# A hybrid transformer block on 8 cores: masks and tables made on the chip, own tokens added by TensorE, the down projection in parts of 384 and 128 columns

### What is the reference?

```
xn = rmsnorm(x) ; proj = xn @ w_in            # q, f, v, g of HGRN2; small latents; mq; three gates
o_a = hgrn2(q, f, v) -> rmsnorm * silu(g)     # linear recurrence, chunks of 64 tokens
o_b = sparse attention: index scores -> top 128 of the causal keys -> softmax over latents
o_c = cross attention to 256 memory tokens
merged = gate0*(o_a @ w0) + gate1*(o_b @ w1) + gate2*(o_c @ w2)
h = x + merged @ w_out
h = h + relu(rmsnorm(h) @ w_up)**2 @ w_down   # 1024 -> 4096 -> 1024
out = rmsnorm(h)
```

### What does the change do?

Five inputs are no longer loaded: the identity, the level masks, the causal mask, the rotary table of the own tokens, and the own tokens in rows.

- GpSimd counts 0 to 511 along the columns (`count_up`) at its start. VectorE compares it with new columns of `col` (15 more, so 54 instead of 39): identity, steps, the level masks as differences of steps, and the causal mask, all on 128 partitions, in six instructions put ahead of its first `w_lo`. ScalarE's two mask copies go.
- The rotary table of the own tokens is copied from the first 64 rows of the keys' table by ScalarE, twice.
- ScalarE copies the own tokens out of `xr` into `x_own`, ahead of its sm splits; TensorE adds them to the `out` banks by matmuls with the identity; VectorE's addition of `xo` becomes a copy out of the bank.
- The `down` banks hold 384 and 128 columns. The last group's four units hold 128 columns each, three for the left bank and one for the right, and the last unit comes as 768 KB and 256 KB.
- The ring has ten slots instead of nine; the memory comes from a smaller reserve (`dynamic_dma_scratch_size=1024`) and tiles that share it less.

```
+DOWN_PARTS = (("left", 0, 3 * P), ("right", 3 * P, N))
-SLOTS = 9
+SLOTS = 10
...
+def first_part(n, units):
+    width = WIDTH_OF.get(units[n][0][0], UNIT)
+    return width // 2 if units[n][0] == ("sm", 0, 0) else width * 3 // 4 if n == len(units) - 1 else 0
...
-                if step == ("sm", 1, 0):
-                    sp.dma_start(ident, const).then_inc(ident_in, 16)
-                    sp.dma_start(rq[:], rope_q).then_inc(rq_in, 16)
-                if step == ("hv", 0, 0):
-                    full(sp, ("ms",))
-                    sp.dma_start(causal[0:Q, :], mask).then_inc(masks_in, 16)
-                    sp.dma_start(lmask[0:Q, :], levmask).then_inc(lmask_in, 16)
-                if at == 0 and step == ("out",):
-                    sp.wait_ge(bias_made, 1)
-                    sp.dma_start(xo[:], xown).then_inc(xo_in, 16)
...
+            pool.iota(count_up[:], [[1, T]], base=0, channel_multiplier=0, allow_small_or_imprecise_dtypes=True).then_inc(
+                counted_up, 1)
...
+            def own_tokens(key, right):
+                for kk in range(right * HP, KT, 4):
+                    for n in range(HP):
+                        side, c = kk // 4, n * P
+                        pe.matmul(bank_of(key)[side * Q:(side + 1) * Q, c:c + P], x_own[:, kk + n, :], ident, start=n == 0,
+                                  stop=False)
...
-                            right, k0 = n // 2, n % 2 * 4
-                            key = ("down", SIDES[right])
-                            for kk in range(4):
-                                if n == UNITS_OF["down"] - 1 and kk < 2:
+                            right = n == UNITS_OF["down"] - 1
+                            key, c = ("down", SIDES[right]), 0 if right else n * P
+                            for kk in range(KT):
+                                if right and kk < 6:
...
+            act.activation(x_own[:], xr[:, :, 0:Q], ACT.Copy).then_inc(x_own_made, 1)
...
+            act.wait_ge(rows_in, 32)
+            for side in range(2):
+                act.activation(rq[side * Q:(side + 1) * Q, :], rk[0:Q, 0, :], ACT.Copy).then_inc(rq_made, 1)
...
+            dve.wait_ge(counted_up, 1)
+            column = lambda at: col[:, at:at + 1]
+            own_count = count_up[:, 0:Q]
+            dve.tensor_scalar(ident, count_up[:, 0:P], column(V_ROW), None, ALU.is_equal).then_inc(ident_made, 1)
+            dve.tensor_tensor(steps[:], own_count.unsqueeze(1).to_broadcast([P, 2 * NL, Q]),
+                              col[:, V_LEVELS:V_LEVELS + 2 * NL].unsqueeze(2).to_broadcast([P, 2 * NL, Q]),
+                              ALU.is_ge).then_inc(steps_made, 1)
+            dve.tensor_scalar(lmask[:, NL * Q:(NL + 1) * Q], own_count, column(V_OWN), None, ALU.is_equal).then_inc(masks_made, 1)
+            dve.tensor_scalar(causal[:, 0:Q], own_count, column(V_OWN), NEG, ALU.is_gt, ALU.mult).then_inc(masks_made, 1)
+            dve.tensor_scalar(causal[:, Q:T], count_up[:, Q:T], column(V_FROM), NEG, ALU.is_lt, ALU.mult).then_inc(masks_made, 1)
+            dve.wait_ge(steps_made, 1)
+            dve.tensor_tensor(lmask[:, 0:NL * Q].rearrange("p (n t) -> p n t", t=Q), steps[:, 0:NL, :], steps[:, NL:2 * NL, :],
+                              ALU.subtract).then_inc(masks_made, 1)
...
-                dve.wait_ge(xo_in, 16)
-                take(dve.tensor_tensor(h1[:, cs], xo[:, cs], bank_of(key)[:, 0:N // 2], ALU.add), key)
+                take(dve.tensor_copy(h1[:, cs], bank_of(key)[:, 0:N // 2]), key)
...
-    nc = bacc.Bacc("TRN2", target_bir_lowering=False, num_devices=CORES)
+    nc = bacc.Bacc("TRN2", target_bir_lowering=False, num_devices=CORES, dynamic_dma_scratch_size=1024)
```

More of the change, by code:

```diff
@@ L209, in split_table, with hybrid_block @@
     return halves
-def hybrid_block(nc, x, xown, mem, stream, w_uk, wuv, const, rope_k, rope_q, levmask, mask, cols, rows, final_rows, out):
+def hybrid_block(nc, x, mem, stream, w_uk, wuv, rope_k, cols, rows, final_rows, out):
     f32, r32 = mybir.dt.float32, mybir.dt.float32r
@@ L686, in packed_by_halves @@
                     free(key)
+                    if first:
+                        first(key, right)
                     for n in range(units):
@@ L696, in packed_by_halves @@
                                 last = pe.matmul(bank_of(key)[side * Q:(side + 1) * Q, 0:hw], lhs(2 * n + kk), w[:, ws:ws + hw],
-                                                 start=n == 0 and kk == 0, stop=n == units - 1 and kk == 1)
+                                                 start=not first and n == 0 and kk == 0, stop=n == units - 1 and kk == 1)
                         if right:
@@ L1041, in _ @@
                                 for side in range(2):
-                                    ws = (kk * 2 + side) * hw
-                                    last = pe.matmul(bank_of(key)[side * Q:(side + 1) * Q, 0:hw], of_rows(uT[:, g, :], k0 + kk),
-                                                     w[:, ws:ws + hw], start=False, stop=k0 + kk == KT - 1)
+                                    ws = (kk * 2 + side) * P
+                                    last = pe.matmul(bank_of(key)[side * Q:(side + 1) * Q, c:c + P], of_rows(uT[:, g, :], kk),
+                                                     w[:, ws:ws + P], start=False, stop=kk == KT - 1 and n >= UNITS_OF["down"] - 2)
                         else:
@@ L1570, in _ @@
             full(dve, ("fin",))
-            for right, side in enumerate(SIDES):
-                key, cs = ("down", side), slice(right * N // 2, (right + 1) * N // 2)
+            for right, (side, from_, to) in enumerate(DOWN_PARTS):
+                key, cs = ("down", side), slice(from_, to)
                 full(dve, key)
-                take(dve.scalar_tensor_tensor(h1[:, cs], bank_of(key)[:, 0:N // 2], h_r2, h1[:, cs], ALU.mult, ALU.add), key)
+                take(dve.scalar_tensor_tensor(h1[:, cs], bank_of(key)[:, 0:to - from_], h_r2, h1[:, cs], ALU.mult, ALU.add), key)
                 taken(dve, key)
@@ L1586, in shape_constants @@
 def shape_constants(core):
-    s, t = np.arange(P)[:, None], np.arange(P)[None, :]
-    const = (s == t).astype(np.float32)
-    s, t = s[:Q], t[:, :Q]
-    levmask = np.concatenate([(s // (2 * m) == t // (2 * m)) & (s % (2 * m) < m) & (t % (2 * m) >= m) for m in LEVELS]
-                             + [s == t], axis=1).astype(np.float32)
+    s = np.arange(P) % Q
+    starts = [np.where(s % (2 * m) < m, s // (2 * m) * (2 * m) + m, 2 * Q) for m in LEVELS]
+    columns = [np.arange(P), s, np.full(P, T - core * Q)] + starts + [at + m for at, m in zip(starts, LEVELS)]
+    columns = np.stack(columns, axis=1).astype(np.float32)
     own = core * Q + np.arange(Q)
     place = np.concatenate([own, own[0] - (T - Q) + np.arange(T - Q)])
-    seen = (place[None, :] >= 0) & (place[None, :] <= own[:, None])
-    mask = np.where(seen, 0.0, NEG).astype(np.float32)
     def table(pos):
@@ L1607, in shape_constants @@
     rope_k = table(np.maximum(place, 0)).reshape(TT, P, QK).transpose(1, 0, 2).reshape(P, TT * QK)
-    return const, levmask, mask, rope_k, table(np.concatenate([own, own]))
+    return columns, rope_k
 def weight_units(a):
@@ L1672, in weight_units @@
         elif step == LAST:
-            turned = down[n * D:(n + 1) * D].reshape(KT, P, D)[list(ROWS_OF_HALVES)].reshape(2, 4, P, 2, 2, N // 2)
-            made[step] = [turned[k0, :, :, :, right].transpose(1, 0, 2, 3).reshape(P, UNIT)
-                          for right in range(2) for k0 in range(2)]
+            turned = down[n * D:(n + 1) * D].reshape(KT, P, D)[list(ROWS_OF_HALVES)].reshape(KT, P, 2, 4, P)
+            made[step] = [turned[:, :, :, c].transpose(1, 0, 2, 3).reshape(P, UNIT) for c in range(4)]
         elif name == "down":
@@ L1682, in weight_units @@
         width = w.shape[1]
-        parts = [(0, width // 2), (width // 2, width)] if in_halves(n, table) else [(0, width)]
+        at = first_part(n, table)
+        parts = [(0, at), (at, width)] if at else [(0, width)]
         if n == 0:
@@ L1706, in lay_out @@
     for core in range(CORES):
-        const, levmask, mask, rope_k, rope_q = shape_constants(core)
+        columns, rope_k = shape_constants(core)
         own = tokens[core * Q:(core + 1) * Q]
```

77 lines of the change are left out of this document (35 added, 42 removed).

### What does the profiler show before the change?

The page is one execution under the profiler, slowest core; times in us unless marked ns, Lnnn a source line. Parts: engine busy times, 40 slices in busy tenths (PEclk is TensorE's granted clock), DMA queues, the critical chain, the costliest instruction groups (busy, mean ns, idle before and its releaser), DMA issues.

```text
span 252.9 us, 3621 instructions; the slowest of 8 cores (249.3 to 252.9 us)
## 1 busy us (share of the span) xinstructions
PE 233.1 (92%) x1451; PEld 145.4 (58%) x1451; DVE 117.1 (46%) x215; ACT 89.7 (35%) x169; POOL 62.5 (25%) x50
## 2 busy tenths in 40 slices
PE   0799999999999999999989999999999999997681
PEld 0678687684466564767978654855433335564351
DVE  2589403476999999999952027522200000000012
ACT  3586348428709450488126025611100111000001
POOL 0006379514711940071819600000000000000000
PEclk9999999999999999999999999999999999999997
DMA  5999999999999999999999999999999999999921
GB/s 134 300 325 339 335 303 340 338 317 355 337 334 347 342 335 322 350 311 298 337 330 345 334 347 320 328 354 328 356 333 343 347 330 306 337 347 334 327 111 41
DMA packets 13284, 79.65 MB, mean 315 GB/s; under 512 B 1874, under 2 KB 2194, under 8 KB 4692
## 3 DMA queue, kind: packets, MB, share of 16 engines
q1 hardware_dynamic: 13268, 79.43, 94.3%
HBM read 79.16 MB, written 0.26 MB: 314 GB/s over the span
## 4 chain that ended last, share of the span: by engine, by line
PE 49%; issue 42%; POOL 3%; DMA 2%; ACT 1%; SPq 0%; DVE 0%; POOLq 0%; ACTq 0%
PE bank L678 13%; PE bank L659 10%; PE bank L660 10%; PE bank L661 10%; POOL w_lo L570 3%; PE bank L708 2%; DMA xr<-in_x 2%; PE bank L931 1%; PE bank L830 1%; PE bank L850 1%; PE bank L920 1%; PE bank L745 1%; ACT w_hi L1085 0%; DVE x_lo L1318 0%; ACT x_hi L1099 0%
## 5 line engine op out<-in xcount | busy, mean ns | idle before, releaser
L570 POOL TENSOR_TENSOR w_lo<-slot,w_hi 128x1024 fp32r<-128x1024 f32 (+1 forms) x17 | 42.5, 2513 | 58.3 <-ACT w_hi L1085 58.2
L678 PE MATMUL bank<-slot,xq 128*64 128x512 f32 (+1 forms) x160 | 33.3, 556 | 0.0
L574 POOL TENSOR_TENSOR stat<-stat 128x2 f32<-128x2 f32 (+3 forms) x5 | 4.8, 960 | 108.1 <-DVE stat L1581 106.1
L678 PE MATMUL bank<-slot,hT 128*64 128x512 f32 x128 | 28.5, 595 | 0.0
L1574 DVE SCALAR_TENSOR_TENSOR h<-bank,stat,h 128x256 f32<-128x256 f32 x2 | 1.0, 484 | 57.3 <-PE bank L1043 57.3
L1085 ACT ACTIVATE w_hi<-slot 128x1024 fp32r<-128x1024 f32 (+1 forms) x18 | 18.3, 1045 | 14.5 <-DMA slot<-in_stream 10.5
L1051 PE MATMUL bank<-slot,uT 128*64 128x256 f32 x192 | 21.6, 381 | 1.7 <-DMA slot<-in_stream 1.5
L659 PE MATMUL bank<-w_hi,x_hi 128*128 128x512 f32 (+2 forms) x64 | 23.0, 360 | 0.0
L660 PE MATMUL bank<-w_lo,x_hi 128*128 128x512 f32 (+2 forms) x64 | 22.5, 352 | 0.0
L661 PE MATMUL bank<-w_hi,x_lo 128*128 128x512 f32 (+2 forms) x64 | 22.5, 351 | 0.0
L659 PE MATMUL bank<-x_hi,w_hi 128*128 128x512 f32 x32 | 14.1, 441 | 7.7 <-DVE x_lo L1318 7.7
(11 more groups left out here) (271 smaller groups left out, 397.8 us busy)
## 6 DMA issues: line engine op xcount, KB each, us to landing
slot<-in_stream SPq DMA_DIRECT2D x66, 1024.0 KB, 18.2
xr<-in_x SPq DMA_DIRECT2D x3, 512.0 KB, 10.0
slot<-in_stream SPq DMA_DIRECT2D x3, 512.0 KB, 28.6
slot<-in_stream SPq DMA_DIRECT2D x2, 640.0 KB, 24.7
memr<-in_mem SPq DMA_DIRECT2D x1, 1024.0 KB, 25.6
slot<-in_stream SPq DMA_DIRECT2D x2, 488.0 KB, 12.2
slot<-in_stream SPq DMA_DIRECT2D x1, 976.0 KB, 19.5
slot<-in_stream SPq DMA_DIRECT2D x2, 256.0 KB, 4.9
```

The source lines that it names most:

```text
L570: pool.tensor_tensor(lo, whole, hi.bitcast(f32), ALU.subtract).then_inc(split_done, 1)
L574: return pool.tensor_tensor(rs, ms, minus_half[:, 0:rs.shape[-1]], ALU.pow)
L678: last = pe.matmul(bank_of(key)[side * Q:(side + 1) * Q, at:at + width], lhs(n * ks + kk), w[:, ws:ws + width], start=kx == 0, stop=kx == ...
```

### How long did it take before?

| | |
|---|---|
| time, median of 2 runs | 254.89 us (254.17 to 255.6) |
| profiled execution | 254.92 us; span of the slowest core 252.9 us |
| spans of the 8 cores | 249.3 to 252.9 us |
| busy: PE, PEld, DVE, ACT, POOL | 92%, 58%, 46%, 35%, 25% |
| bytes moved by the DMA engines | 79.65 MB, mean 315 GB/s |

### What was expected?

The transfers were taken to bound the kernel, the slowest core's end being that of its slowest DMA engine. From 254.92 us, 1.84 for bytes and 0.15 for the tail were subtracted, giving 252.9, range 251.5 to 254.0.

### What happened to the run time?

Faster: a run takes 0.95% less time than it did.

The changed kernel takes 252.25 us (median of 13 runs, 250.41 to 253.18), the kernel before 254.17 (12 runs). The medians differ by 1.9 us; the ratio is 0.9905 with a 95% interval of 0.9876 to 0.9934, so 2.4 us less, between 1.7 and 3.2. The forecast was 2.0 us less, 252.9. The sum came out. Its term for the tenth slot did not, and its term for the bytes holds only beside that slot, as the experiments show. In some executions one die or both were granted a lower TensorE clock and took 4 to 12% longer; the ratios, intervals and mean spans given here leave those cores or executions out, the medians do not.

What follows compares the result with a forecast made beforehand.

Steps and rivals of the forecast that it cites:

- What bounds the kernel: Whole span: the transfers set the end, with no slack and some 10 MB queued; TensorE starts late and has 4.9 us slack.
- Bytes, 1.84 us: Weight queue: five transfers fewer, net 0.615 MB at 335 GB/s, save 1.84 us, range 1.7 to 2.5.
- nothing hides this gain: Weight queue: the bytes' saving shows in full, since the engines are full and TensorE waits at the end, if it keeps up.
- The tenth slot, 0: Ring of weight slots: earlier issue only lengthens a full queue, worth 0, at most some 1 us from closed gaps.
- Rival (c): Whole span: deeper ring closes gaps and small rows cost double, 3 to 3.5 us, but TensorE limits it to 251.9; 13%.
- VectorE at the start, 0.2 to 0.3 us: Start: masks take VectorE 2.6 us, ending about 6.4, mostly hidden by its wait for ScalarE; TensorE starts 0.2 to 0.3 later.
- Rival (d): Start: GpSimd's count holds up VectorE and TensorE's start; 257.2 us if done at 9 us, some 265 with slow masks; 6%.
- TensorE's added work, 1.9 us: Out projection: sixteen added 128-column instructions at 0.118 us cost 1.9 us of TensorE's slack, or 0.9 if overlapped at 0.055.
- the 0.9 forecast: TensorE's slack left at the end, in us: 4.9 less 1.84 for bytes, 1.9 for added matmuls, 0.25 for the start.
- The tail: End of down projection: smaller last piece buys nothing (0.1 us later), smaller evictions save 0.25 us; net -0.15 us.
- rival (a): Down projection's end: narrow matmuls do not run at half the time; 254.8 us at 0.118 each, 253.7 at 0.08; 12%.
- The end stays (b): End of the stream: bytes go but the last DMA engine's lag stays, so only the evictions are saved, 254.7 us; 15%.

Runs made afterwards that it cites:

- the ten-slot run: The kernel before with ten slots in place of nine and the smaller reserve, all its transfers kept: 253.16 us, ratio 0.9969 to the kernel before.
- the halves: The changed kernel with the old down projection (banks of 256 and 256 columns, last unit as 512 and 512 KB): 251.93 us, ratio 0.99 to the kernel before.

### Why was the prediction right, and where it was not?

**What bounds the kernel.** Right at the end, incomplete in the middle. The transfers set the end of the slowest core: putting TensorE's start off by 2.3 us did not move its time, putting 608 KB back cost 0.6 to 1.7 us, and bytes added late cost their full time. But the argument "some 10 MB stand in the queue" was read in one place, at the last unit, and used for the whole span. At 108 us about 3 us of queue were left, and with nine slots and fewer bytes none; TensorE's release of slots set the transfers' pace there.

**Bytes, 1.84 us.** The size was right and the sentence "nothing hides this gain" was not. With ten slots the bytes gave 1.2 to 1.7 us by the ratios and 1.9 by the mean spans. With nine slots they gave 0.6 to 0.9: 352 KB, or 1.1 us, had been removed up to 108 us (the level mask included, which the expectation of the ten-slot run left out), the queue ran dry and gave the rest back.

**The tenth slot, 0.** This step failed. It was the term priced from the wrong stretch, with "at most some 1 us" as its bound; it measured 1.7 us beside the removed bytes and 0.8 where the bytes are still moved. Rival (c), that the deeper ring closes gaps, named the mechanism and gave 251.9; the measured 252.25 lies between it and the forecast. Its other half, that small rows cost double, has nothing for it: the bytes gave 1.9 us at most.

**VectorE at the start, 0.2 to 0.3 us.** It was 0. The masks took 2.3 us, and VectorE could begin 0.7 us sooner than before in this execution (the columns were in at 2.56 us and not at 3.27; why is not known), so they were done at 5.34 us and not at 6.4. Rival (d) had no part: the count took 0.56 us.

**TensorE's added work, 1.9 us.** It was 0.9, the lower of the two prices given; the row chosen as nearest (a 128x128 stationary tile) was not the nearest. What made the other row cheap was its 64 stationary columns and not its alternating halves. This and the start account for some 1.2 of the 1.9 us by which the wait for weights, 2.8 us, is longer than the 0.9 forecast.

**The tail.** The instructions of 128 columns ran at 0.055 us in the down projection, so rival (a) is out, and with it the figure of 81 ns for a stream of 128 columns, from the section "Back-to-back issue gap" of the Trainium skill's page "TensorE: Matmul & The Clock Gate", for these float32 instructions with 64 stationary columns. The evictions saved 0.13 and 0.11 us as forecast, and the halves gave the same time. The chain ahead of them missed: the forecast had the 768 KB in 0.78 us before the last piece and 1.35 us from the last landing to the eviction. In the profiled execution the 768 KB are in at 242.94 and the DMA engines stop soon after 243 us (a share of 0.01 from 243 to 244), so the two landed some 0.2 us apart and the eviction at 245.04 came about 1.9 us behind (both estimates from that share). So the -0.15 of the sum has no run behind it; what was measured is nothing either way.

**The end stays (b).** It did not: the last weights came about 2.8 us sooner, soon after 243 us and not at 245.96. The late DMA engine itself is there in the trace after as well, some three microseconds behind the others; no experiment was aimed at it, and its cause stays open.

That the sum came near, 2.4 measured and 2.0 forecast, is in part luck. Counted by way of nine slots it has two errors that nearly cancel, the bytes at 1.84 where they alone give 0.6 to 0.9 and the slot at 0 where it then gives 1.7. Counted by way of ten slots the bytes are right and the slot's 0.8 is missing, and that is more than the 0.4 by which the sum fell short.

### What carries over to other kernels?

The depth of a prefetch queue is a curve over the span: read the time from issue to landing at its minimum, not where it is convenient, before calling a slot worthless or a saved byte worth its time. Where a share of busy time stays near 1, read the GB/s too: on the slowest core they fell from 335 to 301 with the share at 0.98. Removing bytes in front of a stretch where the compute engine releases the buffers empties the queue sooner; here bytes and depth bought together gave 1.0 us more than the two apart. And for the last transfer before the end, what counts is the work left when it lands. Cutting it into equal pieces, each with its own semaphore, shortened that work on one core's timeline; that it shortens the time is not shown.

### What did the runs show of the hardware that was not expected?

- A float32 matmul instruction of 128 moving columns starts every 0.055 us with 64 stationary columns, whether or not the neighbours alternate between the two column halves (line 685, 172.00 to 172.44 us for eight), and every 0.118 us with 128 stationary columns.
- One DMA engine of 16 ends 2 to 3 us after the rest on the slowest core, before and after the change, with all transfers of the kernel issued by SyncE (shares of 0.05 and 0.06 at the end). In the changed kernel it moves 25 GB/s alone; a sixteenth of the common 335 is 21. On the fastest cores of the changed kernel no engine lags like this.
- Bytes added past 150 us cost their full time (0.79 MB: 2.5 us of mean span, 2.3 at 335 GB/s). The 0.62 MB of the five transfers, over half of them ahead of 108 us, cost 0.9 us with nine slots and 1.9 with ten (1.9 at 335 GB/s).
- A count over 128x512 on GpSimd takes 0.56 us, where its addition of the same shape takes 1.74.
